# Rotary partners of the softmax mixer: cross-block DMAs and a ScalarE copy in place of permutation products

## The chip, the cores and the metric

The kernel runs on one core of a Trainium2 chip. The metric is the device time of one execution in microseconds (us), the median of several runs; lower is better. TensorE (PE in the rows) multiplies matrices into the accumulator memory PSUM, ScalarE (ACT) applies functions and copies, VectorE (DVE) does elementwise work, GpSimd (POOL) does elementwise work on SBUF, and SyncE (SP) issues the DMAs.

## The reference, cut to what matters

Two layers of an encoder run on 288 tokens: 256 of a first chunk and 32 of a later one. In each layer one input projection gives the inputs of four token mixers. Mixer A is the softmax mixer with an indexer; its queries and keys are rotated by position before they are used or returned:

```python
def rope(x, pos):
    half = x.shape[-1] // 2
    ...
    x1, x2 = xf[..., :half], xf[..., half:]
    return jnp.concatenate([x1 * cos - x2 * sin, x2 * cos + x1 * sin], axis=-1).astype(x.dtype)
...
    q_a, k_a, v_a = rope(heads(a_q), pos), rope(heads(a_k), pos), heads(a_v)
    qi = rope(a_qi.reshape(B, T, IDX_HEADS, IDX_DIM), pos)
    ki = rope(a_ki[:, :, None, :], pos)[:, :, 0, :]
```

A head of `q_a` and `k_a` has 64 channels, so the partner of a channel lies 32 channels away. A head of the indexer's `qi` and `ki` has 32 channels, and its partner lies 16 away.

## The kernel before, in words

Activations lie with channels on the 128 partitions and the 288 tokens along the free axis, so two 64-channel heads fill one tile `proj[:, t, :]`. The partner of partition p of such a tile is partition p + 32 or p - 32 in the same group of 64.

The weights come from memory as a stream of pieces of 128 x 1024 numbers. For each piece SyncE loads `raw` (L514, pieces of mixed tiles also L510), ScalarE rounds it to `whi` (`high`, L1266), GpSimd subtracts to get `wlo` (`low`, L596), and TensorE does 24 products for each tile: `whi` with the high and low parts of the activations, `wlo` with the high part (`mixer_tile`, L755 to L757). The ring holds 4 pieces. SyncE loads piece q once piece q - 4 has its `wlo`. ScalarE then takes the finished tile out of PSUM (`take_proj`, L1337, or `take_gate`, L1348). Two PSUM banks alternate for the tiles, so TensorE needs a tile taken before it begins the tile after the next.

Between these tiles, each engine's program has the small work of the mixers at hand-written places: a list of `if t == ...` by the tile's slot `t`. Slots 0 to 25 are the input projection, from 26 on the gates. Slot 14 and 15 are the mixer's queries, 16 and 17 its keys. Every second slot from 8 on also has a quadruple of products for the modulation vectors of the next norm (`mod_pair`, L652); their 1 MB operand `mraw` is loaded by SyncE (`load_mod`, L540) after the quadruple before has been read, so SyncE waits there for TensorE, and then issues one `mraw` and two pieces.

A rotation has three parts. `swap(n)` on TensorE multiplies the tile by a permutation matrix (L779, plain float32, two passes), which puts the partners into PSUM bank 4. `rotate(n)` on VectorE multiplies these by the signed sine (L1816), the tile by the cosine (L1817), and adds them back into `proj` (L1818). The table `SWAP_AT` (L54) sets after which tile the product stands: n = 0, 1, 2 (the indexer's) at slot 4; n = 3 to 6, the mixer's two query and two key tiles, at slots 22, 24, 26 and 28. VectorE rotates n = 3 to 6 at slots 23, 25, 27 and 29. `swap` for n > 3 waits until rotation n - 1 is done, since all four use bank 4. The rotated tiles are first used at slot 42 and when the outputs are stored.

The work around these places is that of mixer D: at slot 22 and 24 ScalarE takes logarithms of masked scores (`soft_log`, L1367 to L1369) and TensorE sums them (`d_log_weights`, L875 to L881); at slot 26 TensorE begins the second pair of heads (`d_scores`, L859).

`gb` is a buffer of 9 tiles for the gates in SBUF; gate g goes to slot g mod 9 and the first gate is taken at slot 26.

Of the kernel before, what the change touches and what calls it, by code (L numbers as in the profile page):

```python
# [27 lines left out]
P = 128  # L28
# [3 lines left out]
T = TP + TS  # L32
# [18 lines left out]
NIN = 26  # L51
ROPED = (AKI, AQI, AQI + 1, AQ, AQ + 1, AK, AK + 1)
ROPED_EARLY = 3
SWAP_AT = {4: (0, 1, 2), 22: (3,), 24: (4,), 26: (5,), 28: (6,)}  # L54
SWAP_BANK = (4, 3, 5, 4, 4, 4, 4)
DOT_BANKS = (2, 3, 4, 6)
MOD_BANK = 5
# [69 lines left out]
def piece_at(slot):  # L127

    return in_no(slot) if slot < NIN else CHUNK0[gate_no(slot - NIN)] // KT
# [73 lines left out]
def encoder(nc, x_fm, mod_first, mod_vecs, c_fm, stream, vecs, consts, final_g, keys_t, vals, kidx_t, logf_past, w_sp_t,  # L203
            y_fm, o_proj, o_ki, o_vb, o_logf, o_conv):
    with ExitStack() as ctx:
# [99 lines left out]
        def signal(name, n):  # L305
            per_layer[name] = n
            return sem(name)
# [39 lines left out]
        up_scaled = signal("up_scaled", NU)  # L347
        up_shifted = signal("up_shifted", NU)
        swapped = signal("swapped", 7)
        roped = signal("roped", 7)  # L350
        w_turned = signal("w_turned", 1)
        ki_turned = signal("ki_turned", 1)
# [130 lines left out]
        def _(sp):  # L483
# [12 lines left out]
            for l in range(DEPTH):  # L496
                def load_piece(q):
                    slot = slot_for(l, q)
                    if l or q >= RING:
                        sp.wait_ge(lo_ready, upto(l, lo_ready, q - RING + 1))  # L500
                    for tile, a, e, c in parts_of(q):
                        o = raw[:, slot, c * P:(c + e - a) * P]
                        if tile[0] == "half":
                            halves = lambda ap: ap.rearrange("p (k h n) -> p k h n", k=KT, h=2)
                            sp.dma_start(halves(raw[:, slot, :])[:, :, c, :],
                                         halves(stream[l, tile[1]])[:, :, 0, :]).then_inc(raw_loaded[slot], 16)
                        elif tile[0] == "branch":
                            w = stream[l, NMOD + NIN + 4 * KT + 2 * BRANCHES[tile[1]] + tile[2] // 4]
                            n = tile[2] % 4 * P
                            sp.dma_start(o.rearrange("p (k n) -> p k n", n=P),  # L510
                                         w.rearrange("p (k n) -> p k n", k=2)[:, a:e, n:n + P]).then_inc(raw_loaded[slot], 16)
                        else:
                            w = stream[l, tile[1] if tile[0] == "piece" else NMOD + NIN + KT * BRANCHES[tile[1]] + tile[2]]
                            sp.dma_start(o, w[:, a * P:e * P]).then_inc(raw_loaded[slot], 16)  # L514

                for q in range(RING + RING * l):
                    load_piece(q)
                if l == 0:
                    sp.dma_start(cst[:, EARLY_CONST:], consts[:, EARLY_CONST:]).then_inc(consts_loaded, 16)
                    sp.dma_start(fg[:], final_g).then_inc(consts_loaded, 16)  # L520
                sp.wait_ge(bank_free[0], taken(l, 0))
                sp.wait_ge(bank_free[1], taken(l, 0))
                sp.wait_ge(mod_ready, upto(l, mod_ready, 0))
                sp.dma_start(vec[:], vecs[l]).then_inc(vecs_loaded, 16)
                sp.dma_start(wsp[:], w_sp_t[l]).then_inc(vecs_loaded, 16)
                sp.dma_start(lfp[:], logf_past[l]).then_inc(vecs_loaded, 16)

                def out_rounds():

                    with sp.Fori(0, (NSTEP - S_OUT) // 4) as r:  # L530
                        for q in (S_OUT, S_OUT + 2):
                            sp.wait_ge(lo_ready, upto(l, lo_ready, r * 4 + (q - 2)))
                            for j in range(2):
                                slot = slot_for(l, q + j)
                                sp.dma_start(raw[:, slot, :], rounds[l, r * 2 + (NMOD + q + 1) // 2, j]).then_inc(raw_loaded[slot], 16)

                def load_mod(n):

                    sp.wait_ge(mod_read, upto(l, mod_read, n))
                    sp.dma_start(mraw[:], rounds[l, NIN // 2 + n].rearrange("s p n -> p s n")).then_inc(mod_loaded, 32)  # L540

                after = {piece_at(mod_step(n)) + 6: n + 1 for n in range(mod_pairs(l) - 1)}
                stores = dict(enumerate((AK, AV, CK, CV, DK, DV)))
                first_store = piece_at(33) + 6
                for q in range(RING, S_OUT):
                    if l == 0 or q >= 2 * RING:
                        load_piece(q)
                    if q == 5:
                        load_mod(0)
                    if q == 6:  # L550
                        sp.dma_start(kix[:], kidx_t[l]).then_inc(kix_loaded, 16)
                    if q == 7:
                        sp.dma_start(kvk[:], keys_t[l, 2]).then_inc(kv_d_loaded, 16)
                        sp.dma_start(kvv[:], vals[l, 2]).then_inc(kv_d_loaded, 16)
                    if q in after:
                        load_mod(after[q])
                    if q == piece_at(32) + 5:
                        sp.wait_ge(d_out, upto(l, d_out))
                        sp.dma_start(kvk[:], keys_t[l, 1]).then_inc(kv_c_loaded, 16)
                        sp.dma_start(kvv[:], vals[l, 1]).then_inc(kv_c_loaded, 16)  # L560
                    if q == piece_at(41) + 5:
                        sp.wait_ge(pv_done, upto(l, pv_done, 4))
                        sp.dma_start(kvk[:], keys_t[l, 0]).then_inc(kv_a_loaded, 16)
                        sp.dma_start(kvv[:], vals[l, 0]).then_inc(kv_a_loaded, 16)
                    if q == first_store:
                        sp.wait_ge(roped, upto(l, roped))
                        sp.wait_ge(ki_spread, upto(l, ki_spread))
                        sp.wait_ge(f_ready, upto(l, f_ready))
                        sp.sem_inc(settled, 1)
                        sp.wait_ge(vb_ready, upto(l, vb_ready))  # L570
                        sp.dma_start(o_ki[l], proj[0:IDX, AKI, :]).then_inc(proj_stored, 16)
                        sp.dma_start(o_vb[l, 0], proj[:, BV, TP:T]).then_inc(proj_stored, 16)
                        sp.dma_start(o_vb[l, 1], proj[:, BV + 1, TP:T]).then_inc(proj_stored, 16)
                        sp.dma_start(o_logf[l], lf[0:NH, :]).then_inc(proj_stored, 16)
                    if 0 <= q - first_store < 6:
                        t = stores[q - first_store]
                        sp.dma_start(o_proj[l, q - first_store], proj[:, t:t + 2, :]).then_inc(proj_stored, 16)
                out_rounds()
                sp.wait_ge(tap_ready, upto(l, tap_ready))
                sp.dma_start(o_conv[l], tail[:].rearrange("p t s c -> p t (s c)")).then_inc(tail_stored, 16)  # L580
# [59 lines left out]
        def _(pe):  # L640
# [47 lines left out]
            for l in range(DEPTH):  # L688
# [74 lines left out]
                def swap(n):  # L763

                    t = ROPED[n]
                    if l + n == 0:
                        pe.wait_ge(consts_loaded, 16 * 2)
                    i = in_no(MISC if t == AKI else t)
                    pe.wait_ge(bank_free[i % 2], taken(l, i // 2 + 1))
                    if n == 3:  # L770
                        pe.wait_ge(v_tok, upto(l, v_tok, 1))
                    elif n > 3:
                        pe.wait_ge(roped, upto(l, roped, n))
                    perm = C_PI if n < ROPED_EARLY else C_PA
                    if t == AKI:
                        mm(ps[0:IDX, SWAP_BANK[n], 0:T], cst[0:IDX, perm:perm + IDX], proj[0:IDX, MISC, :], start=True,
                           stop=True).then_inc(swapped, 1)
                        return
                    mm(ps[:, SWAP_BANK[n], 0:T], cst[:, perm:perm + P], proj[:, t, :], start=True, stop=True).then_inc(swapped, 1)  # L779

                def index_dots(n):

# [441 lines left out]
        def _(act):  # L1224
# [25 lines left out]
            for l in range(DEPTH):  # L1250
# [84 lines left out]
                def take_proj(q, t, bank):  # L1335
                    act.wait_ge(piece_done, upto(l, piece_done, q + 1))
                    A(proj[:, t, :], ps[:, bank, 0:T], ACT.Copy, scale=cst[:, C_QS + t:C_QS + t + 1]).then_inc(bank_free[bank], 1)  # L1337

                def take_gate(q, b, m):
                    g, t = KT * b + m, TURN0[q]  # L1340
                    act.wait_ge(piece_done, upto(l, piece_done, q + 1))
# [108 lines left out]
                for q, tile in enumerate(TILES):  # L1450
# [3 lines left out]
                    if tile[0] == "branch":  # L1454
# [3 lines left out]
                                merged_high(m)  # L1458
                        continue
                    t = slot_of(tile)  # L1460
                    if 9 <= t < 13:
                        for n in range(4 * (t - 9), 4 * (t - 8)):
                            relu(n)
# [917 lines left out]
```

## Time and profile before

| | |
|---|---|
| median of 3 runs | 1114.75 us (1114.19 to 1116.99) |
| the profiled execution, first to last instruction (span) | 1111.5 us |
| TensorE busy | 1086.6 us (98%) |
| ScalarE, VectorE, GpSimd busy | 596.6, 554.5, 699.3 us |
| DMA engines | q1 54.1% of 16 engines' span, 192 GB/s of memory traffic |

The profile describes one execution. It gives the span and no other time of that execution; the timed runs are 3.25 us above it by their median, which is what lies before the first and after the last instruction and the spread between runs. In a timeline row the first number is the start in us from the span's beginning, the second the length, then engine, line, operation, output and inputs, shapes and count; square brackets give idle time before it and who ended it. Matmul lengths overlap, since matmuls are pipelined: the cost of one on TensorE is read from start to start.

### The profile page before, as it was taken

The numbers are of one execution on the slowest core, as the hardware profiler recorded it, in microseconds if no ns is written. First come the engines' busy times: TensorE is split into PE (matmuls) and PEld (weight loads), VectorE is DVE, ScalarE is ACT, GpSimd is POOL, SyncE is SP. The second block draws the span as 40 slices with busy tenths as digits, with TensorE's granted clock in tenths as the row PEclk, the third lists the DMA queues.
The fourth block names the chain that finished last, engine by engine and source line by source line (L and its number), as shares of the span: only waits on it lengthen the run. The fifth ranks groups of instructions, "written<-read, shape, count | busy, mean of one in ns | idle before, by whom it ended". The sixth has DMA issues, their size and how long they took to land.

```text
span 1111.5 us, 23055 instructions
## 1 busy us (share of the span) xinstructions
PE 1086.6 (98%) x8290; PEld 991.6 (89%) x8290; DVE 554.5 (50%) x1337; ACT 596.6 (54%) x1114; POOL 699.3 (63%) x319
## 2 busy tenths in 40 slices
PE   5999999999999999999999999999999999999996
PEld 2887888788899999999998788888999999999996
DVE  4557433455266755553247662454626775555212
ACT  3564545445447766565456544445554676565542
POOL 0874544445567887778877445444657788777882
PEclk9999999999999999999999999999999999999999
DMA  9955646756654355445566555574634435444541
GB/s 358 355 209 223 231 160 232 264 195 226 225 189 153 129 184 180 152 155 185 186 209 244 217 205 186 209 244 164 208 124 136 172 121 189 164 174 152 189 163 74
DMA packets 85695, 214.97 MB, mean 193 GB/s; under 512 B 13336, under 2 KB 33376, under 8 KB 85360
## 3 DMA queue, kind: packets, MB, share of 16 engines
q1 hardware_dynamic: 85616, 213.88, 54.1%
q8 instruction: 54, 0.88, 0.3%
q14 instruction: 25, 0.20, 0.1%
HBM read 208.80 MB, written 5.05 MB: 192 GB/s over the span
## 4 chain that ended last, share of the span: by engine, by line
PE 72%; issue 11%; POOL 8%; DVE 4%; DMA 2%; ACT 2%; SPq 1%; POOLq 0%; DVEq 0%; ACTq 0%
PE ps L720 11%; PE ps L716 11%; PE ps L717 11%; PE ps L755 8%; PE ps L756 7%; POOL wlo L596 7%; PE ps L757 7%; PE ps L652 2%; PE ps L708 2%; PE ps L707 2%; PE ps L706 2%; PE ps L1172 2%; DMA raw<-stream 1%; DVE hup L1737 1%; DMA first<-mod_first 1%
## 5 line engine op out<-in xcount | busy, mean ns | idle before, releaser
L596 POOL TENSOR_TENSOR wlo<-raw,whi 128x1024 fp32r<-128x1024 f32 x282 | 675.0, 2398 | 361.2 <-ACT whi L1266 303.3
L1266 ACT ACTIVATE whi<-raw 128x1024 fp32r<-128x1024 f32 x202 | 211.4, 1053 | 86.1 <-PE ps L720 62.6
L755 PE MATMUL ps<-hh,whi 128*128 128x288 f32 x816 | 249.3, 306 | 0.8 <-ACT gb L1348 0.6
L756 PE MATMUL ps<-hl,whi 128*128 128x288 f32 x816 | 241.8, 296 | 0.0
L757 PE MATMUL ps<-hh,wlo 128*128 128x288 f32 x816 | 241.3, 296 | 0.0
L755 PEld LDWEIGHTS ps<-hh,whi 128*128 128x128 f32 x816 | 153.7, 188 | 38.6 <-issue 35.5
L717 PE MATMUL ps<-ol,whi 128*128 128x290 f32 x576 | 156.9, 297 | 0.0
L716 PE MATMUL ps<-oh,whi 128*128 128x290 f32 x576 | 156.7, 297 | 0.0
L756 PEld LDWEIGHTS ps<-hl,whi 128*128 128x128 f32 x816 | 153.9, 189 | 0.0
L757 PEld LDWEIGHTS ps<-hh,wlo 128*128 128x128 f32 x816 | 153.7, 188 | 0.0
L716 PEld LDWEIGHTS ps<-oh,whi 128*128 128x128 f32 x576 | 108.9, 189 | 0.0
L717 PEld LDWEIGHTS ps<-ol,whi 128*128 128x128 f32 x576 | 108.7, 189 | 0.0
L1573 ACT ACTIVATE conv<-ps,vec 128x290 f32<-128x290 f32 x88 | 52.2, 594 | 96.2 <-DVE ps L2172 96.2
L1348 ACT ACTIVATE gb<-ps,vec 128x288 f32<-128x288 f32 x64 | 32.1, 502 | 131.8 <-PE ps L757 131.8
L716 PE MATMUL ps<-fah,whi 128*128 128x290 f32 x352 | 95.9, 297 | 0.0
L717 PE MATMUL ps<-fal,whi 128*128 128x290 f32 x352 | 95.8, 297 | 0.0
L720 PE MATMUL ps<-oh,wlo 128*128 128x290 f32 x576 | 90.0, 299 | 0.0
L2174 DVE SCALAR_TENSOR_TENSOR conv<-ps,vec,conv 128x290 f32<-128x290 f32 x88 | 45.7, 519 | 80.0 <-ACT tail L1577 80.0
L1273 ACT ACTIVATE whi<-raw 128x1024 fp32r<-128x1024 f32 x80 | 84.7, 1059 | 0.0
L720 PEld LDWEIGHTS ps<-oh,wlo 128*128 128x128 f32 x576 | 82.2, 189 | 0.0
L716 PEld LDWEIGHTS ps<-fah,whi 128*128 128x128 f32 x352 | 66.6, 189 | 0.0
L717 PEld LDWEIGHTS ps<-fal,whi 128*128 128x128 f32 x352 | 66.6, 189 | 0.0
(289 smaller groups left out, 1914.6 us busy)
## 6 DMA issues: line engine op xcount, KB each, us to landing
raw<-stream SPq DMA_DIRECT2D x228, 512.0 KB, 4.3
mraw<-stream SPq DMA_DIRECT2D x40, 1024.0 KB
raw<-stream SPq DMA_DIRECT2D x88, 128.0 KB, 4.8
raw<-stream SPq DMA_DIRECT2D x24, 384.0 KB, 5.4
first<-mod_first SPq DMA_DIRECT2D x16, 512.0 KB, 11.5
raw<-stream SPq DMA_DIRECT2D x28, 256.0 KB, 5.0
o_proj<-proj SPq DMA_DIRECT2D x12, 288.0 KB
kvk<-keys_t SPq DMA_DIRECT2D x6, 512.0 KB, 3.8
```

The costliest lines, as they stand in the source:

```text
L596: nc.gpsimd.tensor_tensor(wlo[:, slot, :], raw[:, slot, :], whi[:, slot, :].bitcast(F32), ALU.subtract).then_inc(lo_ready, 1)
L716: mm(out, whi[:, slot, i * P:(i + 1) * P], high, start=(i == 0 and first), stop=False)
L717: mm(out, whi[:, slot, i * P:(i + 1) * P], low, start=False, stop=False)
L720: last = mm(out, wlo[:, slot, i * P:(i + 1) * P], high, start=False, stop=(i == len(terms) - 1 and final))
L755: mm(out, whi[:, slot, w], high, start=(i == 0), stop=False)
L756: mm(out, whi[:, slot, w], low, start=False, stop=False)
L757: last = mm(out, wlo[:, slot, w], high, start=False, stop=(i == len(terms) - 1))
L1266: A(whi[:, slot, :], raw[:, slot, :], ACT.Copy).then_inc(hi_ready, 1)
L1273: A(whi[:, slot, :], raw[:, slot, :], ACT.Copy).then_inc(hi_ready, 1)
L1348: A(gb[:, g % GB, :], ps[:, t % 2, 0:T], ACT.Sigmoid if g in DIRECT else ACT.Identity, bias=vec[:, v:v + 1]).then_inc(bank_free[t % 2], 1)
L1573: A(conv[:, u, :], ps[:, bank, 2:2 + CC], ACT.Identity, scale=vec[:, at(V_CONV + 2 * 2 * FT + g * FT)], bias=vec[:, at(V_CB + g * FT)])
L2174: conv_link(V.scalar_tensor_tensor(conv[:, u, :], up[:, 1:1 + CC], w[1], conv[:, u, :], ALU.mult, ALU.add))
```

## The change

The four permutation products of the mixer's queries and keys in each layer (n = 3 to 6) are gone from TensorE. For each of them SyncE issues four DMAs (`move_partners`), each 32 partitions x 288 numbers (36 KB), that copy `proj` into `gb[:, n, :]` with the two 32-partition blocks of each head exchanged. They stand behind the load of the piece 8 places after the tile, ahead of the next piece. ScalarE then copies `gb[:, n, :]` to PSUM bank 4 (`take_partner`) at slots 22, 24, 26 and 28, right behind the rounding of a piece and ahead of that slot's other ScalarE work. It waits for the four DMAs of that tile and, from n = 4, for the rotation before. `rotate` on VectorE is unchanged and reads bank 4 as before. The indexer's three products at slot 4 stay.

```diff
-SWAP_AT = {4: (0, 1, 2), 22: (3,), 24: (4,), 26: (5,), 28: (6,)}
+SWAP_AT = {4: (0, 1, 2)}
+PARTNER_AT = {22: 3, 24: 4, 26: 5, 28: 6}
...
+        partners_loaded = signal("partners_loaded", 4 * 4 * 16)
...
+                def move_partners(n):
+
+                    t = ROPED[n]
+                    sp.wait_ge(bank_free[in_no(t) % 2], taken(l, in_no(t) // 2 + 1))
+                    for r in range(0, P, 64):
+                        for a, b in ((r, r + 32), (r + 32, r)):
+                            sp.dma_start(gb[a:a + 32, n, :], proj[b:b + 32, t, :]).then_inc(partners_loaded, 16)
...
                     if q in after:
                         load_mod(after[q])
+                    for n in range(ROPED_EARLY, len(ROPED)):
+                        if q == in_no(ROPED[n]) + 8:
+                            move_partners(n)
...
-                    if n == 3:
-                        pe.wait_ge(v_tok, upto(l, v_tok, 1))
-                    elif n > 3:
-                        pe.wait_ge(roped, upto(l, roped, n))
-                    perm = C_PI if n < ROPED_EARLY else C_PA
...
-                    mm(ps[:, SWAP_BANK[n], 0:T], cst[:, perm:perm + P], proj[:, t, :], start=True, stop=True).then_inc(swapped, 1)
+                    mm(ps[:, SWAP_BANK[n], 0:T], cst[:, C_PI:C_PI + P], proj[:, t, :], start=True, stop=True).then_inc(swapped, 1)
...
+                def take_partner(n):
+                    act.wait_ge(partners_loaded, upto(l, partners_loaded, (n - ROPED_EARLY + 1) * 4 * 16))
+                    if n > ROPED_EARLY:
+                        act.wait_ge(roped, upto(l, roped, n))
+                    A(ps[:, SWAP_BANK[n], 0:T], gb[:, n, :], ACT.Copy).then_inc(swapped, 1)
...
                     t = slot_of(tile)
+                    if t in PARTNER_AT:
+                        take_partner(PARTNER_AT[t])
```

SyncE's program in the first layer, from the load of pieces 18 and 19 on; `raw` is a weight piece, `mraw` the operand of the modulation products. Before:

```order
L540 DMA mraw<-stream 128x2x1024
L514 DMA raw<-stream 128x1024 x2
L540 DMA mraw<-stream 128x2x1024
L514 DMA raw<-stream 128x1024 x2
L540 DMA mraw<-stream 128x2x1024
L514 DMA raw<-stream 128x1024 x2
L540 DMA mraw<-stream 128x2x1024
```

And now, over the same stretch:

```order
L550 DMA mraw<-stream 128x2x1024
L516 DMA raw<-stream 128x1024 x2
L550 DMA mraw<-stream 128x2x1024
L545 DMA gb<-proj 32x288 x4
L516 DMA raw<-stream 128x1024
L545 DMA gb<-proj 32x288 x4
L516 DMA raw<-stream 128x1024
L550 DMA mraw<-stream 128x2x1024
L545 DMA gb<-proj 32x288 x4
L516 DMA raw<-stream 128x1024
L545 DMA gb<-proj 32x288 x4
L516 DMA raw<-stream 128x1024
L550 DMA mraw<-stream 128x2x1024
```

Four small DMAs now stand ahead of each of the pieces 22 to 25, always behind an `mraw`, never ahead of one in the same group of three.

TensorE's program at the end of slot 22 in the first layer, with the modulation products behind the tile. Before:

```order
L755 MATMUL ps<-hh,whi 128x288
L756 MATMUL ps<-hl,whi 128x288
L757 MATMUL ps<-hh,wlo 128x288
L779 MATMUL ps<-proj,cst 128x288
L652 MATMUL ps<-mraw,cpad 32x512 x4
L755 MATMUL ps<-hh,whi 128x288
```

And now:

```order
L768 MATMUL ps<-hh,whi 128x288
L769 MATMUL ps<-hl,whi 128x288
L770 MATMUL ps<-hh,wlo 128x288
L665 MATMUL ps<-mraw,cpad 32x512 x4
L768 MATMUL ps<-hh,whi 128x288
```

The permutation product is gone and nothing takes its place; the modulation products follow the tile directly.

## Rows read from the trace of the kernel before

**Rows 1.** The page, part 1: engine, busy microseconds, share of the span, instructions.
```profile
PE 1086.6 (98%) x8290; PEld 991.6 (89%) x8290; DVE 554.5 (50%) x1337; ACT 596.6 (54%) x1114; POOL 699.3 (63%) x319
```

**Rows 2.** The waits of TensorE: total, times, longest.
```profile
PE ps L652 <- DMA first<-mod_first: 11.3, 3, 10.4
...
PE ps L755 <- ACT gb L1348: 0.6, 2, 0.4
```

**Rows 3.** Windows over the partner tiles of both layers: busy time, granted clock, DMA share.
```profile
130.00:165.00 35.00, 35.00 (x273) 28.43 (x273) 10.53 (x26) 16.04 (x25) 15.60 (x8) 1.00 0.49 186
...
668.00:704.00 36.00, 36.00 (x280) 29.42 (x279) 11.03 (x28) 16.78 (x27) 16.60 (x8) 1.00 0.51 189
```

**Rows 4.** The source line of the partner products: duration min/median/max in ns.
```profile
L779 PE MATMUL ps<-proj,cst x24: 404/405/510, 47.5 to 701.9; 128*128 128x288 f32 x24
```

**Rows 5.** Timeline of TensorE where partner products stand: start, length.
```profile
130.36 0.29 PE L757 MATMUL ps<-hh,wlo 128*128 128x288 f32 x1
130.49 0.65 PE L779 MATMUL ps<-proj,cst 128*128 128x288 f32 x2
131.07 1.06 PE L652 MATMUL ps<-mraw,cpad 128*32 128x512 f32 x8
...
141.33 0.29 PE L757 MATMUL ps<-hh,wlo 128*128 128x288 f32 x1
...
141.95 1.02 PE L875 MATMUL ps<-d_keep,cst 128*128 128x512 f32 x2
...
151.55 0.29 PE L757 MATMUL ps<-hh,wlo 128*128 128x288 f32 x1
...
152.25 0.70 PE L859 MATMUL ps<-proj 64*128 64x256 f32 x4
...
701.56 0.29 PE L757 MATMUL ps<-hh,wlo 128*128 128x288 f32 x1
...
702.27 1.07 PE L652 MATMUL ps<-mraw,cpad 128*32 128x512 f32 x8
```

**Rows 6.** The same view where no partner product stands between.
```profile
120.65 0.30 PE L757 MATMUL ps<-hh,wlo 128*128 128x288 f32 x1
120.87 0.70 PE L859 MATMUL ps<-proj 64*128 64x256 f32 x4
...
167.67 0.29 PE L757 MATMUL ps<-hh,wlo 128*128 128x288 f32 x1
167.81 1.02 PE L875 MATMUL ps<-d_keep,cst 128*128 128x512 f32 x2
...
195.47 0.29 PE L757 MATMUL ps<-oh,wlo 128*128 128x288 f32 x1
195.69 1.07 PE L652 MATMUL ps<-mraw,cpad 128*32 128x512 f32 x8
```

**Rows 7.** ScalarE by line and form: a copy from SBUF to PSUM, 128x288.
```profile
L1289 ACT ACTIVATE ps<-x 128x288 f32<-128x288 f32 x4 | 1.6, 406 | 1.8 <-DVE x L1782 1.8
```

**Rows 8.** Timeline of ScalarE: a piece rounded, a tile taken.
```profile
121.38 1.05 ACT L1266 ACTIVATE whi<-raw 128x1024 fp32r<-128x1024 f32 x1
...
131.06 0.48 ACT L1337 ACTIVATE proj<-ps,cst 128x288 f32<-128x288 f32 x1
```

**Rows 9.** Timeline of SyncE's DMA issues: start, length, line, transfer.
```profile
105.23 0.91 SPq L514 DMA_DIRECT2D raw<-stream  x2
...
132.65 2.67 SPq L514 DMA_DIRECT2D raw<-stream  x2
...
187.95 0.35 SPq L571 DMA_DIRECT2D o_ki<-proj  x1
...
695.29 0.41 SPq L540 DMA_DIRECT2D mraw<-stream  x1
```

**Rows 10.** DMA issues by line, 90 to 170 us: count, KB, landing.
```profile
raw<-stream SPq DMA_DIRECT2D x14, 512.0 KB, 6.0
```

**Rows 11.** Timeline of VectorE: the first product of a rotation.
```profile
142.22 0.47 DVE L1816 TENSOR_TENSOR ps<-ps,cst 128x288 f32<-128x288 f32 x1 [6.95 <-PE ps L779]
```

More of the change, by code:

```diff
@@ L769, in swap @@
                     pe.wait_ge(bank_free[i % 2], taken(l, i // 2 + 1))
-                    if n == 3:
-                        pe.wait_ge(v_tok, upto(l, v_tok, 1))
-                    elif n > 3:
-                        pe.wait_ge(roped, upto(l, roped, n))
-                    perm = C_PI if n < ROPED_EARLY else C_PA
                     if t == AKI:
-                        mm(ps[0:IDX, SWAP_BANK[n], 0:T], cst[0:IDX, perm:perm + IDX], proj[0:IDX, MISC, :], start=True,
+                        mm(ps[0:IDX, SWAP_BANK[n], 0:T], cst[0:IDX, C_PI:C_PI + IDX], proj[0:IDX, MISC, :], start=True,
                            stop=True).then_inc(swapped, 1)
                         return
-                    mm(ps[:, SWAP_BANK[n], 0:T], cst[:, perm:perm + P], proj[:, t, :], start=True, stop=True).then_inc(swapped, 1)
+                    mm(ps[:, SWAP_BANK[n], 0:T], cst[:, C_PI:C_PI + P], proj[:, t, :], start=True, stop=True).then_inc(swapped, 1)
                 def index_dots(n):
```

## The prediction

> **What bounds the kernel now.** I read the engine totals first. TensorE is busy 1086.6 of 1111.5 us, the others at most 63% [rows 1]. Busy does not yet mean that it sets the pace, so I read its waits next. The list is headed by 11.3 us for the first modulation weights at the start of the program; a wait within the weight stream, for a gate tile that ScalarE takes, is 0.6 us in all [rows 2]. Then the stretches that the change touches: in 130 to 165 us, and in 668 to 704 us for the second layer, TensorE is busy for the whole window, at a granted clock of 1.00 (the 2.4 GHz level), while ScalarE is busy 16.0 of 35 us and the DMA engines 49% [rows 3]. So TensorE's own instructions set the pace there: what leaves its program shortens the kernel by its start-to-start cost, unless another engine has less than that in hand.
>
> **What the removed products cost.** The source line of the partner products has 24 records, at 405 ns each [rows 4]; a float32 product leaves two, so these are 12 products, of which the 4 of the indexer stay and 8 go. 16 records x 405 ns = 6.5 us would be too much, since lengths overlap. I take start to start instead, from the last product of the tile to the first of what follows, and subtract what the same boundary takes with no partner product between.
> - Slot 22: the tile's last product starts at 130.36, the modulation products at 131.07, 0.71 us apart [rows 5]. The direct boundary of the same two lines, 195.47 to 195.69, is 0.22 [rows 6]. The product costs 0.49. Slot 28 has the same boundary; the last of them, in layer two, is 701.56 to 702.27, again 0.71 [rows 5].
> - Slot 24: 141.33 to 141.95 is 0.62 [rows 5], and direct, 167.67 to 167.81, it is 0.14 [rows 6]: 0.48.
> - Slot 26: 151.55 to 152.25 is 0.70 [rows 5], and direct, 120.65 to 120.87, it is 0.22 [rows 6]: 0.48.
>
> A layer gives 0.49 + 0.48 + 0.48 + 0.49 = 1.94 us, both 3.88. The upper bound takes the direct boundary to cost no more than the 0.13 us between the tile's last product and the partner product (130.36 to 130.49, [rows 5]): (0.58 + 0.48 + 0.57 + 0.58) x 2 = 4.4 us.
>
> **What is added on SyncE.** Per layer 16 DMAs of 32 partitions x 288. Their nearest row is the store of the indexer's key, of the same shape, with the other end in memory: 0.35 us to issue [rows 9]. A set of four takes 4 x 0.35 = 1.4 us, and two sets stand in one gap between `mraw` loads. The second piece behind them was issued at about 105.23 + 0.46 = 105.7 [rows 9]; pieces in this part land 6.0 us after issue [rows 10], so at 111.7, and ScalarE rounds this one (piece 23) at 121.38 [rows 8]. The cover is 9.7 us, against 8 x 0.35 = 2.8 us of new issues. The other bound is the longest pair of issues in the rows, 2.67 us for two, 1.34 each [rows 9]: 8 x 1.34 = 10.7 us, 1.0 us beyond the cover. I take 0.35, for the shape, and so nothing for the path. The bytes, 16 x 36 KB = 0.6 MB a layer, are little more than one piece, on DMA engines that are half idle [rows 3].
>
> The data itself: the first set is issued from 105.2 on and used at slot 22, where ScalarE takes the tile only at 131.06 [rows 8]. Over 20 us are between, less some 3 for the work ahead of that take, against a landing of 6.0 [rows 10]. I cost the new wait at zero.
>
> **What is added on ScalarE.** Eight copies SBUF to PSUM of 128 x 288. The same form has a row: 406 ns [rows 7]. 8 x 0.41 = 3.2 us. Behind a copy queue, in order, the logarithms of mixer D, the take of the tile and the next rounding. At slot 22 the take begins at 131.06 [rows 8], 0.70 after the tile's last product has started at 130.36 [rows 5], so ScalarE has next to nothing in hand there and the whole 0.41 us delays the release of the bank. TensorE needs that bank two tiles later, after slot 23 and its small work, and slot 24's tile ends only at 141.33 [rows 5] (24 products at 0.13 us start to start are 3.2 us, so it begins near 138). Some 6 us are in hand. I take zero; the lower bound of the gain has all 3.2 us on the path.
>
> **What else moves.** VectorE's rotation at slot 25 waited 6.95 us for the product [rows 11]; it now begins earlier, and nothing waits for rotated tiles before slot 42. The copy also waits for the rotation before it. At slot 26 that is the one that started at 142.22 [rows 11], three operations of this length, so done by 143.7, and slot 26 ends on TensorE only at 151.55 [rows 5]; ScalarE comes to its copy there one tile earlier, near 149. The wait of SyncE ahead of each set is for a tile taken 8 pieces before, and holds nothing. The clock stays where it is, since no idle time enters TensorE's stream. A stall that goes lets SyncE's release by the modulation products come earlier by the same amount, so the stream moves along.
>
> **Sum.** 1111.5 - 3.9 = 1107.6 us of span. The runs shown lie 3.25 us above the span by their median (1114.75), so the forecast is 1110.9 us, 0.35% less. What a measurement of this kernel can tell from no change is about 0.3%, or 3.3 us, and the sum is only just beyond it.
>
> **Rivals.**
> - *The products were cover for `mraw`.* The 1 MB operand of the modulation products is issued at 695.29 [rows 9] and used at 702.27 [rows 5], 6.98 us later, and a pair with a partner product between leaves now 6.5. If the operand lands later than that, TensorE waits for it at slots 22 and 28. At most the gain of these four places is lost, 4 x 0.49 = 1.96 us, and 1.9 stay: 1112.8. For it: pieces issued behind such an operand land only 6.0 us after issue [rows 10]. Against it: the operand is ahead of them and should be in before they are.
> - *ScalarE's copies come out on the path.* 3.9 - 3.2 = 0.7 us gained, 1114.1. For it: ScalarE's take at slot 22 has no slack of its own. Against it: the two-bank distance above, and ScalarE busy 46% of the window [rows 3].
> - *The small DMAs hold SyncE's queue; slower.* The place is the gap with two sets, ahead of pieces 22 and 23, and again 24 and 25. Once eight issues outlast the 9.7 us of cover, ScalarE waits for a piece, and I let all of that pass to TensorE, in two gaps of two layers. It eats the gain when 4 x (8i - 9.7) = 3.9, at i = 1.33 us an issue. At 1.5 us each it is 4 x 2.3 = 9.2 us lost, net 5.3 slower: 1120.1. For it: pairs of issues of 2.67 us exist, at just that 1.34 each [rows 9]. Against it: those are 512 KB pieces; the 36 KB one took 0.35 [rows 9].
> - *Nothing goes.* The products stood in time that TensorE would have spent waiting: 1114.8. Against it stands a busy share of 35.00 in 35 [rows 3].
>
> The row for the same shape shows 0.35 us to issue [rows 9]. The Trainium skill (SBUF — State Buffer, "The DMA setup-cost knee") speaks against many small transfers: each pays a roughly fixed 2 us whatever its size, and by "Door 1: The DMA port swizzle" of the same page 32 partitions reach only half of the ports. By an estimate from the page's figure, were that fixed time spent one after another in the queue, eight would be 16 us, 6.3 beyond the cover, and the third rival would come to 4 x 6.3 - 3.9 = 21 us slower; as latency that overlaps, which the page says it mostly is, it changes nothing in the sum. No row of the kernel before shows such small transfers back to back.
>
> **How the numbers follow.** Forecast 66%, `mraw` 14%, ScalarE 10%, the queue 5%, nothing 5%. In the forecast case the value lies between 3.3 and 4.4 us of gain most times, and a run-to-run shift of half a us puts one in ten of its cases inside 0.3%: faster 0.61, with a little from the `mraw` case; same 0.33; slower 0.06. The range goes from 1109.4 (4.4 us of gain and one of spread) to 1114.1 (the copies on the path).
>
> **What would show it.** In the profile of the changed kernel: TensorE's line of partner products has 8 records instead of 24; the boundaries at slots 22 and 28 are 0.22 us, at 24 0.14 and at 26 0.22; the small DMAs issue in 0.3 to 0.5 us each; ScalarE's copies take 0.41 us with no wait for DMA ahead of them; TensorE has no new wait; both windows are shorter by 1.9 us. It is wrong if TensorE shows a wait on `mraw`, on a taken tile or on `wlo` in these windows, or if pieces 22 to 25 are waited for by ScalarE.

## The result and the profile after

The changed kernel takes 1109.98 us (median of 8 runs, 1108.96 to 1111.53) against 1114.09 us before (8 runs, 1113.09 to 1118.74). The ratio is 0.9956, with a 95% interval of 0.9943 to 0.9968. That is faster by more than 0.3% at either end of the interval. The forecast was 1110.9 us, 0.9 us above the measured median. As a ratio it is 0.9965, which the interval includes.

The page of the changed kernel: span, and busy time by engine (compare [rows 1]).

```profile
span 1108.0 us, 23061 instructions
...
PE 1084.2 (98%) x8274; PEld 990.6 (89%) x8274; DVE 558.7 (50%) x1337; ACT 599.5 (54%) x1122; POOL 699.4 (63%) x319
```

TensorE has 16 records fewer and is 2.4 us less busy. Its timeline at the four places in the first layer, and the modulation products at slots 20 and 30 of both layers, which serve as marks (start, length, line, operation):

```profile
123.31 1.06 PE L665 MATMUL ps<-mraw,cpad 128*32 128x512 f32 x8
...
131.13 0.30 PE L770 MATMUL ps<-hh,wlo 128*128 128x288 f32 x1
...
131.36 1.07 PE L665 MATMUL ps<-mraw,cpad 128*32 128x512 f32 x8
...
141.63 0.29 PE L770 MATMUL ps<-hh,wlo 128*128 128x288 f32 x1
...
141.76 1.02 PE L883 MATMUL ps<-d_keep,cst 128*128 128x512 f32 x2
...
151.35 0.30 PE L770 MATMUL ps<-hh,wlo 128*128 128x288 f32 x1
...
151.58 0.70 PE L867 MATMUL ps<-proj 64*128 64x256 f32 x4
...
162.09 0.30 PE L770 MATMUL ps<-hh,wlo 128*128 128x288 f32 x1
...
162.32 1.06 PE L665 MATMUL ps<-mraw,cpad 128*32 128x512 f32 x8
...
659.80 1.06 PE L665 MATMUL ps<-mraw,cpad 128*32 128x512 f32 x8
...
698.80 1.07 PE L665 MATMUL ps<-mraw,cpad 128*32 128x512 f32 x8
```

The boundaries are now 0.23, 0.13, 0.23 and 0.23 us, where [rows 5] had 0.71, 0.62, 0.70 and 0.71, and they equal the direct ones of [rows 6] to 0.01 us. TensorE still has no idle time there; the same view as [rows 3], with the changed kernel's granted clock of 1.00:

```profile
130.00:165.00 35.00, 35.00 (x279) 29.16 (x278) 13.19 (x28) 17.99 (x31) 16.82 (x8) 1.00 0.55 199
```

The same marks in the kernel before (the last of the four, 702.27, is in [rows 5]):

```profile
122.54 1.06 PE L652 MATMUL ps<-mraw,cpad 128*32 128x512 f32 x8
...
163.50 1.06 PE L652 MATMUL ps<-mraw,cpad 128*32 128x512 f32 x8
...
661.31 1.06 PE L652 MATMUL ps<-mraw,cpad 128*32 128x512 f32 x8
```

Slot 20 to slot 30 took 163.50 - 122.54 = 40.96 us and takes 162.32 - 123.31 = 39.01: 1.95 less. In the second layer it was 702.27 - 661.31 = 40.96 and is 698.80 - 659.80 = 39.00: 1.96 less. The sum is 3.91 us, where the prediction had 3.88. The span is 3.5 us shorter: in this execution the first mark comes 0.77 us later than in the profiled one before, and the stretches between and behind the windows are 0.36 us shorter.

SyncE's queue in the second gap with two sets, and the operand for slot 28 (compare [rows 9]):

```profile
114.51 0.41 SPq L550 DMA_DIRECT2D mraw<-stream  x1
114.97 3.06 SPq L545 DMA_DIRECT2D gb<-proj  x4
118.08 0.58 SPq L516 DMA_DIRECT2D raw<-stream  x1
118.70 2.73 SPq L545 DMA_DIRECT2D gb<-proj  x4
121.47 0.58 SPq L516 DMA_DIRECT2D raw<-stream  x1
124.44 0.42 SPq L550 DMA_DIRECT2D mraw<-stream  x1
...
155.84 0.41 SPq L550 DMA_DIRECT2D mraw<-stream  x1
```

Four small DMAs take 2.4 to 3.1 us, so 0.6 to 0.77 us each, not the 0.35 of the prediction. SyncE is done at 122.05 and waits until 124.44 for TensorE. Where the partner data lands, with count, KB and median us from issue:

```profile
gb<-proj SPq DMA_DIRECT2D x32, 36.0 KB, 3.7
```

ScalarE at slot 22: the copy and the take of the tile (compare [rows 7, 8]).

```profile
129.18 0.40 ACT L1351 ACTIVATE ps<-gb 128x288 f32<-128x288 f32 x1
...
132.16 0.48 ACT L1345 ACTIVATE proj<-ps,cst 128x288 f32<-128x288 f32 x1
```

The copy takes 0.40 us and waits for nothing. It does push the take: 132.16 is 1.03 after the start of the tile's last product at 131.13, where it was 0.70 before, and TensorE never notices.

### The profile page after: what moved, and what is told of

It reads as the page before. It is cut to its first block, busy times and chain, and to the rows that moved or that the text cites. A ratio compares the mean times of both kernels' runs of the same rounds, so it can differ in the third digit from the quotient of the medians.

```text
span 1108.0 us, 23061 instructions
## 1 busy us (share of the span) xinstructions
PE 1084.2 (98%) x8274; PEld 990.6 (89%) x8274; DVE 558.7 (50%) x1337; ACT 599.5 (54%) x1122; POOL 699.4 (63%) x319
## 4 chain that ended last, share of the span: by engine, by line
PE 91%; DVE 4%; ACT 2%; DMA 2%; issue 1%; SPq 1%; DVEq 0%; POOL 0%; ACTq 0%
PE ps L768 12%; PE ps L733 11%; PE ps L729 11%; PE ps L730 11%; PE ps L769 11%; PE ps L770 10%; PE ps L665 4%; PE ps L721 2%; PE ps L720 2%; PE ps L719 2%; PE ps L1180 2%; PE ps L659 1%; DVE hup L1753 1%; DMA raw<-stream 1%; DMA first<-mod_first 1%
```

## The experiments

All ratios below are against the kernel before, run on the same chip beside the kernels measured. The rows `again` to `doubled` were measured together, so were `copies12`, `blocks` and `small16`, then `small8`, `spread8` and `index_too`, and the last two. The median before was 1115.30, 1113.59, 1114.37 and 1114.36 us in these four groups. Where traces are compared, "the two windows" are the stretches between the marks above, and each kernel's figure is the change of their sum against the profiled kernel before. For `small16` it is left out, since marks are missing in its trace.

| kernel | median us (runs) | ratio, 95% interval | two windows, us |
|---|---|---|---|
| again | 1109.66 (5) | 0.9957 (0.9942 to 0.9972) | -3.91 |
| only_removed | 1110.17 (6) | 0.9959 (0.9944 to 0.9973) | -3.90 |
| only_added | 1114.49 (13) | 0.9992 (0.9981 to 1.0002) | +0.12 |
| doubled | 1116.34 (11) | 1.0019 (1.0010 to 1.0028) | +3.82 |
| copies12 | 1110.58 (9) | 0.9974 (0.9962 to 0.9987) | -3.90 |
| blocks | 1109.41 (5) | 0.9960 (0.9946 to 0.9974) | -3.91 |
| small16 | 1167.50 (4) | 1.0484 (1.0467 to 1.0502) | |
| small8 | 1122.84 (9) | 1.0066 (1.0043 to 1.0090) | +4.66 |
| spread8 | 1109.31 (10) | 0.9954 (0.9935 to 0.9973) | -3.91 |
| index_too | 1109.02 (10) | 0.9947 (0.9928 to 0.9965) | -3.92 |
| blocks_two | 1109.86 (12) | 0.9961 (0.9946 to 0.9976) | -3.91 |
| index_two | 1109.68 (10) | 0.9956 (0.9941 to 0.9971) | -3.91 |

The question was, first, whether the eight boundaries are the whole gain, since the timing read 4.1 us by the medians and 4.9 by the ratio, and second, how much cover the additions really have.

### The change once more

> The changed kernel once more, for a narrower comparison. Theory (eight boundaries on TensorE, 0.48 to 0.49 us each, and nothing else): 3.9 us less than before, ratio 0.9965. Rival (something beside them gives another us, as the first timing's 0.9956 suggests): 4.9 us less, ratio 0.9956.

The ratio of 0.9957 repeats the first reading. Its interval includes both 0.9965 and 0.9956, so timing alone does not settle it. As a value it lies with the rival, 0.9956.

### The removal alone

```diff
+                    if n >= ROPED_EARLY:
+                        pe.sem_inc(swapped, 1)
+                        return
                     mm(ps[:, SWAP_BANK[n], 0:T], cst[:, perm:perm + P], proj[:, t, :], start=True, stop=True).then_inc(swapped, 1)
```

> The kernel before with the mixer's eight partner products left out and nothing in their place: TensorE keeps their waits and counts the signal up, VectorE rotates with whatever bank 4 holds. No small DMAs, no ScalarE copies. Theory: as the changed kernel, 3.9 us less than before, since what was added is covered. Rival (part of the gain comes from the additions' side, or part of it is eaten by them): differs from the changed kernel by over 1 us, either way.

This kernel leaves the partners out, so its rotations are wrong, and its work on TensorE is that of the changed kernel. Its ratio and its windows are those of the changed kernel too. The small DMAs and the copies neither give nor take anything that can be measured.

### The additions alone

```diff
+                            sp.dma_start(gb[a:a + 32, n, :], proj[b:b + 32, t, :]).then_inc(partners_loaded, 16)
...
+                def take_partner(n):
+                    act.wait_ge(partners_loaded, upto(l, partners_loaded, (n - ROPED_EARLY + 1) * 4 * 16))
+                    A(gb[:, n, :], gb[:, n, :], ACT.Copy)
```

> The kernel before with its products kept, and the 32 small DMAs and eight ScalarE copies added (the copy goes from gb to gb in place, and nobody waits for it). Theory: within 0.5 us of before; a small DMA issues in 0.6 us and a copy takes 0.4 us, both within what ScalarE and SyncE have in hand. Rival (additions cost something that the removal outweighs): 1 to 3 us slower than before.

0.9992 with 1 inside the interval, and 0.12 us in the windows. This is the same answer from the other side: what the windows gain is all in what left TensorE.

### The products doubled

```diff
+                    if n >= ROPED_EARLY:
+                        mm(ps[:, SWAP_BANK[n], 0:T], cst[:, perm:perm + P], proj[:, t, :], start=True, stop=True)
                     mm(ps[:, SWAP_BANK[n], 0:T], cst[:, perm:perm + P], proj[:, t, :], start=True, stop=True).then_inc(swapped, 1)
```

> The kernel before with each of the mixer's eight partner products done twice into the same bank. Theory (TensorE sets the pace there and a product costs 0.48 us start to start): 8 x 0.48 = 3.8 us slower than before, each boundary longer by 0.48. Rival (products stand in time that TensorE would wait anyway): under 1 us slower.

TensorE at slot 22 of this kernel:

```profile
131.49 0.29 PE L757 MATMUL ps<-hh,wlo 128*128 128x288 f32 x1
131.62 0.65 PE L780 MATMUL ps<-proj,cst 128*128 128x288 f32 x2
132.11 0.65 PE L781 MATMUL ps<-proj,cst 128*128 128x288 f32 x2
132.69 1.06 PE L652 MATMUL ps<-mraw,cpad 128*32 128x512 f32 x8
```

The second product starts 0.49 us after the first, and the boundary is 1.20 instead of 0.71. Eight more products cost 3.82 us in the windows, and eight fewer gave 3.91. The timed cost is smaller, 0.19% or 2.1 us with an interval of 1.1 to 3.1, and does not reach 3.8. The timings and the windows differ here by 0.6 to 1.7 us, in either direction. Part of that they have in common: `again`, `only_removed` and `doubled` are all measured against the same executions of the kernel before, whose median, 1115.30, is the highest of the four groups.

### ScalarE's slack

```diff
+                    for _ in range(11):
+                        in_order(A(ps[:, SWAP_BANK[n], 0:T], gb[:, n, :], ACT.Copy))
                     A(ps[:, SWAP_BANK[n], 0:T], gb[:, n, :], ACT.Copy).then_inc(swapped, 1)
```

> The changed kernel with each ScalarE copy of partners done twelve times in order, some 5 us in place of 0.4 at each of the eight places. The prediction put what TensorE has in hand behind ScalarE at slot 22 at some 6 us. Theory (that slack is real): within 1 us of the changed kernel, or a loss of at most 1 to 2 us at the one or two places where the slack is smaller. Rival (ScalarE is level with TensorE, as the take at slot 22 with no idle ahead of it suggests): most of 8 x 4.8 = 38 us lost.

ScalarE at slot 22: eleven copies, the twelfth, and the take of the tile.

```profile
129.51 4.88 ACT L1352 ACTIVATE ps<-gb 128x288 f32<-128x288 f32 x11
134.41 0.42 ACT L1353 ACTIVATE ps<-gb 128x288 f32<-128x288 f32 x1
...
137.40 0.48 ACT L1345 ACTIVATE proj<-ps,cst 128x288 f32<-128x288 f32 x1
```

The twelve copies take 5.3 us in place of 0.4, the take of the tile comes that much later, and the windows are as short as ever. Of the slack of some 6 us that the prediction read there, the added 4.9 are shown. The ratio is 0.14% above that of `blocks` in the same group (1.2 us by the medians), with intervals that overlap; by the trace, the copies cost TensorE nothing in these windows, and whether they cost something elsewhere is open.

### No DMA at all

```diff
-                    A(ps[:, SWAP_BANK[n], 0:T], gb[:, n, :], ACT.Copy).then_inc(swapped, 1)
+                    for r in range(0, P, 64):
+                        for a, b in ((r, r + 32), (r + 32, r)):
+                            i = A(ps[a:a + 32, SWAP_BANK[n], 0:T], proj[b:b + 32, t, :], ACT.Copy)
+                    i.then_inc(swapped, 1)
```

> No DMAs at all: ScalarE copies the four 32-partition blocks of a tile from proj to the exchanged blocks of PSUM bank 4, four copies of 32x288 in place of one of 128x288. Theory (TensorE's boundaries are all that counts, ScalarE has slack): as the changed kernel within 0.5 us, with 1.2 us more of ScalarE at each place. Rival (ScalarE's extra 1.2 us, 8 times, reaches TensorE): up to 9.6 us slower than the changed kernel.

```profile
128.87 1.66 ACT L1351 ACTIVATE ps<-proj 32x288 f32<-32x288 f32 x4
```

That row is ScalarE's four copies of 32 x 288 in this kernel: 1.66 us, each reading one block of partitions and writing another. The time is that of the changed kernel, twice (`blocks`, `blocks_two`). For a shift by whole 32-partition blocks the DMAs are not needed.

### How far the queue's cover goes

The prediction's slower rival had SyncE's queue as its place. These kernels move the same bytes in more pieces: 16 DMAs of 8 partitions a tile, then 8 of 16 (a step of 16 in place of the 8 in this diff).

```diff
-                            sp.dma_start(gb[a:a + 32, n, :], proj[b:b + 32, t, :]).then_inc(partners_loaded, 16)
+                            for c in range(0, 32, 8):
+                                sp.dma_start(gb[a + c:a + c + 8, n, :],
+                                             proj[b + c:b + c + 8, t, :]).then_inc(partners_loaded[n - ROPED_EARLY], 16)
```

> The changed kernel with each tile's partners moved by 16 DMAs of 8 partitions in place of 4 of 32, the same bytes. At the 0.63 us an issue that the changed kernel's trace shows, a set is 10 us of SyncE and a gap with two sets 20 us, where the cover before ScalarE waits is 9.7 us. Theory (the queue rival's arithmetic holds from its point on, with what TensorE has in hand behind ScalarE taken off): ScalarE waits for weight pieces in both layers, and the kernel is 4 to 40 us slower. Rival (an issue's length goes by its bytes, so 16 small ones cost as 4): within 1 us of the changed kernel.

53.9 us slower than the kernel before, and so some 58 slower than the changed one, beyond the 40 that I expected at most. TensorE's waits (total, times, longest):

```profile
PE ps L667 <- DMA mraw<-stream: 48.1, 4, 14.5
```

And one set of SyncE's issues there:

```profile
105.14 10.87 SPq L546 DMA_DIRECT2D gb<-proj  x16
```

Sixteen take 10.9 us, 0.68 each, though each is only 9 KB: an issue does not go by its bytes. And what TensorE waits for is `mraw`, not a weight piece. SyncE, still busy with small DMAs, comes to the load of the next modulation operand only at 128.14 (124.44 in the changed kernel), and TensorE has no second buffer for it. That made the place a question of its own, put with 8 DMAs a tile, where the two accounts differ.

> The changed kernel with each tile's partners moved by 8 DMAs of 16 partitions. At 0.65 us an issue, two sets are 10.4 us of SyncE, with two pieces 11.6, against some 9.9 us from one mraw issue to the next. Theory A (SyncE becomes late for the next mraw, and TensorE waits for it, as with 16): SyncE falls behind by 1 to 2 us in each of the two gaps of a layer; less what mraw has in hand between landing and use, 1 to 8 us slower than the changed kernel, with waits of TensorE named mraw. Theory B (the prediction's: the pieces are what is late, with 9.7 us of cover and some more behind ScalarE): 10.4 us overrun it by 0.7 in each gap, none of it reaches TensorE, within 0.5 us of the changed kernel.

SyncE's issues from one `mraw` to the next, TensorE's modulation products at slots 20 and 22, and three windows (us, busy time of five engines, granted clock, DMA share, GB/s):

```profile
117.74 0.45 SPq L552 DMA_DIRECT2D mraw<-stream  x1
118.25 4.95 SPq L546 DMA_DIRECT2D gb<-proj  x8
...
123.86 4.94 SPq L546 DMA_DIRECT2D gb<-proj  x8
...
129.84 0.46 SPq L552 DMA_DIRECT2D mraw<-stream  x1
```

```profile
123.96 1.06 PE L667 MATMUL ps<-mraw,cpad 128*32 128x512 f32 x8 [1.26 <-DMA mraw<-stream]
...
135.75 1.67 PE L667 MATMUL ps<-mraw,cpad 128*32 128x512 f32 x8 [3.68 <-DMA mraw<-stream]
```

```profile
132.00:136.00 4.00, 0.32 (x5) 0.16 (x8) 2.75 (x8) 2.24 (x4) 2.05 (x2) 1.00 1.00 395
136.00:140.00 4.00, 4.00 (x20) 2.65 (x13) 0.86 (x3) 0.00 (x0) 0.70 (x1) 0.57 0.62 222
140.00:144.00 4.00, 4.00 (x29) 3.16 (x27) 0.31 (x1) 1.93 (x4) 0.65 (x1) 1.00 1.03 424
```

SyncE needs 12.1 us from one `mraw` to the next, and TensorE stands 1.26 and then 3.68 us for the operand. Account A's place is right, and B falls. The size was missed: 1122.84 us, 13.5 slower than `spread8` in the same group, which is as fast as the changed kernel, against 1 to 8 expected. A second term explains the rest: after the 3.68 us stand the granted clock is 0.57 for 4 us, near the lower level of 1.2 GHz, so these 4 us hold 1.7 us less work. For the first layer, 1.26 + 3.68 + 1.7 = 6.6 us; by the marks, 1.30 us are lost ahead of slot 20's, and the window to slot 30 is 3.35 longer than before's, so 3.35 + 1.95 = 5.30 longer than the changed kernel's: 6.6 as well. In the second layer TensorE stands 2.10 us (until 668.61) and 1.68 us (until 679.92), and the granted clock is 0.72 from 668 to 674 us, another 1.7: 5.5 us together. The two layers account for 12.1 us; the profiled spans, 1119.9 and 1108.0, are 11.9 apart.

> As small8, the same 64 DMAs, but one set of 8 in each gap between mraw loads in place of two (behind pieces 21, 23, 25 and 27). Theory A: 5.2 us and two pieces fit in every gap, no wait for mraw, as the changed kernel within 0.5 us. Rival (the number of small transfers or their bytes on the DMA engines costs, wherever they stand): the same loss as small8.

```diff
-                        if q == in_no(ROPED[n]) + 8:
+                        if q == in_no(AQ) + 8 + 2 * (n - ROPED_EARLY):
```

```profile
114.37 6.14 SPq L546 DMA_DIRECT2D gb<-proj  x8
120.57 1.05 SPq L516 DMA_DIRECT2D raw<-stream  x2
123.84 0.41 SPq L552 DMA_DIRECT2D mraw<-stream  x1
```

The same 64 DMAs, one set in each gap: SyncE is done at 121.62, 2.2 us ahead of TensorE's release, and all of the loss is gone. It is the time of SyncE's queue that cost, not the bytes or the count on the DMA engines.

### One more product off TensorE

```diff
-SWAP_AT = {4: (0, 1, 2)}
-PARTNER_AT = {22: 3, 24: 4, 26: 5, 28: 6}
+SWAP_AT = {4: (0, 1)}
+PARTNER_AT = {7: 2, 22: 3, 24: 4, 26: 5, 28: 6}
...
+                    for r in range(0, P, 32):
+                        for a, b in ((r, r + 16), (r + 16, r)):
+                            sp.dma_start(gb[a:a + 16, n, :], proj[b:b + 16, t, :]).then_inc(index_loaded, 16)
```

> The kernel of blocks (no mixer products, ScalarE block copies) in which the product of the indexer's second query tile (n = 2, slot 4) is gone as well: 8 DMAs of 16 partitions behind the load of piece 8, one ScalarE copy at slot 7. Theory (TensorE sets the pace there as well): another 2 x 0.5 = 1.0 us less than blocks, 4.9 less than before, ratio 0.9956. Rival (pieces come late in the first microseconds, where ScalarE already waits for them): nothing gained or up to 5 us lost in the first layer, 0.5 gained in the second.

> The kernel of blocks once more, beside index_two on the same chip. Theory: 3.9 us less than before in the two windows, ratio 0.9965; earlier timings of this gain lay at 0.9956 to 0.9960, so 0.996 is what I expect to read. Rival (the timings' extra is chance of those runs): 0.9965 or more.

> The kernel of index_too once more, beside blocks_two. Theory (the indexer's second product was on TensorE's path too): 1.0 us below blocks_two. Rival (the first layer's part is eaten by late pieces or by VectorE's first rotations): within 0.5 us of blocks_two.

TensorE at slot 4 of the second layer, in `index_too` and, below it, in the changed kernel:

```profile
584.44 0.75 PE L786 MATMUL ps<-proj,cst 128*128 128x288 f32 x2
584.82 0.51 PE L718 MATMUL ps<-oh,whi 128*128 128x290 f32 x1
```

```profile
584.28 1.24 PE L787 MATMUL ps<-proj,cst 128*128 128x288 f32 x4
585.14 0.51 PE L719 MATMUL ps<-oh,whi 128*128 128x290 f32 x1
```

Product to next tile is 0.38 us instead of 0.86, so 0.48 are gone there, and the same in both layers would be 0.96. `index_too` read 0.9947 against the kernel before, where 0.9956 was expected. But beside each other the medians are 1109.68 and 1109.86, 0.2 us apart. That is neither 1.0 nor clearly nothing: the runs of one kernel spread over 3.6 and 6.8 us there, so timing does not settle it.

The traces show more. From this product to the modulation products of slot 8, the second layer takes 15.83 and 16.07 us in the two executions without the product, and 16.80 and 16.81 in those of `blocks` and `blocks_two`. In the first layer the boundary is 0.38 too, but the same stretch takes 16.22 and 16.44 us, against 16.36 and 16.31: by slot 8 no gain is left. The rival named the first layer, but two executions of each do not settle it, since other kernels that keep the product take 16.31 to 17.04 us there. So in these executions 0.7 to 1.0 us are gained in the second layer, and nothing is shown for the first.

## Why the prediction was right or wrong

**What bounds the kernel.** Right. In 35 us around these places TensorE has no idle time before or after, and each of the eight kernels that left SyncE in time for `mraw` moved the windows by the products' cost alone, to 0.12 us.

**The products' cost, 3.88 us.** Right to 0.03 us by the marks. Reading start to start and subtracting the direct boundary was what made it so: 16 records x 405 ns would have said 6.5, and the upper bound of 4.4 is excluded by boundaries of 0.13 and 0.23.

**The step from span to time.** This is the step that failed: the mechanism was right, and the term of the sum that was mis-sized is the 3.25 us between the profiled span and the median of three runs, which the prediction took as a constant to be added. Eight executions of the changed kernel lie 1.75 to 1.91 us above their own spans, and so do those of the kernel before in the four groups (1.75 to 1.86). So the profiled execution before took about 1111.5 + 1.85 = 1113.35 us, on the fast side of its own runs, and the other 1.4 of the 3.25 is spread between executions. The forecast of 1110.9 was 0.9 us high. The median of the three runs, 1114.75, lay 0.66 above that of eight, 1114.09; the rest, 0.26, is the gain, 4.11 by the medians where the sum had 3.85. From the median of eight, 3.9 less would have been 1110.2, against 1109.98. The change, put at 0.35% with a third of the chance on no measurable difference, was read as 0.44%.

**What of the timed gain is beyond 3.9 us** stays open. Six timings of kernels with exactly this gain in the windows (the first, `again`, `only_removed`, `blocks`, `spread8`, `blocks_two`) read 0.9954 to 0.9961, or 4.3 to 5.1 us. Each interval includes 3.9, but all six lie on one side of it, and `blocks_two` was meant to show whether that was chance and did not bring it back to 0.9965. The fastest execution of each, against the fastest before beside it, is 3.8 to 4.5 us lower (1108.95 against 1112.76 in `again`), though mostly with more executions before, which makes this figure small. So part of the excess may lie in how far the executions before spread above their fastest. The traces show no second place, but there is only one of the kernel before, and it is of a fast execution. Two executions of the changed kernel differ mainly ahead of the first mark: it stands at 122.39 in `again` and at 123.31 in the first.

**SyncE's issues.** The size was wrong, 0.35 us taken and 0.6 to 0.77 measured. The row used was a single DMA of that shape, not a series. The prediction's sign of 0.3 to 0.5 us an issue failed with it; its other bound, 1.34, held. Eight issues took 3.06 + 2.73 = 5.8 us, twice the 2.8 that it took and far from the 16 of its estimate with a fixed 2 us each. It cost nothing here.

**The queue rival** had the right place and the wrong victim. The cover of 9.7 us was that of a weight piece. The first thing to be late is the next `mraw`: in the changed kernel the second gap leaves SyncE 124.44 - 122.05 = 2.4 us. With 0.41 for the `mraw` issue and 1.2 for two pieces in 9.9 us, eight issues overrun it from 1.04 us each by this estimate, and not from 1.2. From there on the `mraw` is late by the overrun; once that is more than its landing leaves in hand, TensorE stands, and in `small8` a lower clock came on top.

**The `mraw` rival** did not come about, but by less than I thought. The operand for slot 28 is issued at 155.84 and used at 162.32, 6.48 us later, and in `small8`, where TensorE waited for them, one landed 135.75 - 129.84 = 5.9 and another 6.2 us after issue. If it lands alike here, 0.3 to 0.6 us was in hand.

**ScalarE's copies and the waits.** Right: 0.40 us for 0.41, no wait for the DMAs, which land in 3.7 us, and 4.9 us of slack are shown.

## What to carry to other kernels

On an engine that never waits, a removed instruction is worth its start-to-start cost less the direct boundary, and marks in the trace (an instruction that both versions have) confirm it to hundredths where timings cannot. When transfers are put into a queue, ask for each load behind them, and not for the nearest one alone, how long after its release it is needed: here the single-buffered operand had less in hand than the ring of four. A shift by whole 32-partition blocks can be done by ScalarE's copy that reads one block and writes another, with no DMA.

## What the hardware showed that I had not expected

One execution shows what can make a run slow. VectorE and GpSimd in `only_added`, in its profiled execution (span 1117.7 us), and the same product in the kernel before:

```profile
50.66 7.65 DVE L1832 TENSOR_TENSOR scr<-proj,cst 32x288 f32<-32x288 f32 x1
```

```profile
48.98 2.44 POOL L609 TENSOR_TENSOR wlo<-raw,whi 128x1024 fp32r<-128x1024 f32 x1
51.33 2.17 POOL L627 TENSOR_TENSOR hl<-work,hh 128x288 fp32r<-128x288 f32 x3
53.41 2.46 POOL L609 TENSOR_TENSOR wlo<-raw,whi 128x1024 fp32r<-128x1024 f32 x1
55.75 2.26 POOL L627 TENSOR_TENSOR hl<-work,hh 128x288 fp32r<-128x288 f32 x3
```

```profile
49.98 0.51 DVE L1813 TENSOR_TENSOR scr<-proj,cst 32x288 f32<-32x288 f32 x1
```

A VectorE product of 32 x 288 with both inputs in SBUF took 7.65 us instead of 0.51. It ended at 58.31, just after the eight GpSimd operations shown, which run without a break, had ended at 58.01. TensorE then waited 3.00 us for the rotated tile and 0.68 for ScalarE, and its granted clock was 0.59 from 60 to 64 us. The mark at slot 20 of this execution is 5.80 us later than before's (128.34 against 122.54). The Trainium skill (SBUF — State Buffer, "Who interferes with whom") says that a VectorE instruction with two SBUF inputs contends with a GpSimd instruction that reads SBUF, that the shared port pair is an exclusive lock, and, of VectorE's 2-port modes, that whoever issues first has the pair for the whole of its instruction. The two ends 0.3 us apart agree with contention, but if it was that, the wait went on over eight GpSimd instructions and not one, and the measurement decides. That it was contention is argued from this one case. GpSimd worked without a break beside the same product in the kernel before too, from 42.34 us on, and there it took 0.51; what made the difference is open. In 14 profiled executions the product of the first layer took 0.51 to 1.62 us in thirteen, and 7.65 once.

In `small8` the granted clock was 0.57 over 4 us after TensorE had been busy for 0.32 of 4 us, and was back at 1.00 in the next 4.
